# Forget attention: the causal mask added by GpSimd to the row of sums, rows of blocks last to first

**Profile.** One profiled execution on the slowest core, in us unless ns is written; L12 is line 12 of the kernel. 1 busy time (PEld: TensorE's weight loads), 2 busy tenths in 40 slices (PEclk: granted clock), 3 DMA queues, 4 the chain that ended last, 5 costly groups with the idle time before them and its releaser, 6 DMA issues. The chain is left out here.

```text
span 2554.5 us, 37875 instructions
## 1 busy us (share of the span) xinstructions
PE 2360.5 (92%) x14748; PEld 1844.7 (72%) x14748; DVE 1363.7 (53%) x2347; ACT 909.4 (36%) x2015; POOL 563.2 (22%) x432
## 2 busy tenths in 40 slices
PE   5999999999977999879999989999799999999889
PEld 3556666566555677658888868887589989999767
DVE  3555655665564334379996243443355455555554
ACT  3332332333232100033333244555145565555422
POOL 0424432442442000043442010111011101111123
PEclk9999999999988999989999999999899999999889
DMA  7111120111011132123332312220032212222112
GB/s 269 50 47 36 49 63 19 57 57 41 16 50 56 47 116 99 66 66 99 100 99 99 117 34 68 65 67 34 20 95 75 75 50 75 75 75 76 57 51 83
DMA packets 222164, 178.32 MB, mean 70 GB/s; under 512 B 11988, under 2 KB 197059, under 8 KB 218847
## 3 DMA queue, kind: packets, MB, share of 16 engines
q1 hardware_dynamic: 221536, 176.32, 22.1%
q10 hardware_dynamic: 511, 0.37, 0.0%
HBM read 174.57 MB, written 2.10 MB: 69 GB/s over the span
## 5 line engine op out<-in xcount | busy, mean ns | idle before, releaser
L244 PE MATMUL bank<-dsw_slabs_r,dsw_h_high_r 128*128 128x384 f32 x1536 | 402.6, 343 | 5.2 <-ACT dsw_h_fm_r L2312 2.6
L771 PE MATMUL bank<-h_fm,slab_ring 128*128 128x512 f32 (+1 forms) x768 | 303.0, 526 | 9.0 <-DVE inverse_t L1263 6.5
L244 PEld LDWEIGHTS bank<-dsw_slabs_r,dsw_h_high_r 128*128 128x128 f32 x1536 | 272.3, 189 | 14.9 <-issue 8.5
L244 PE MATMUL bank<-dsw_slabs_r,dsw_h_fm_r 128*128 128x384 f32 x768 | 258.3, 336 | 0.0
L771 PEld LDWEIGHTS bank<-h_fm,slab_ring 128*128 128x128 f32 x768 | 136.6, 193 | 102.4 <-issue 88.6
L1761 DVE SCALAR_TENSOR_TENSOR ffn_gated_fm<-ffn_grid,ffn_conv_columns,ffn_gated_fm 128x512 f32<-128x512 f32 x176 | 194.8, 1107 | 7.7 <-ACT ffn_gated_fm L1718 2.2
L244 PE MATMUL bank<-ffn_h_high_r,slab_ring_r 128*128 128x512 f32 x480 | 152.2, 395 | 6.4 <-POOL ffn_h_fm_r L618 3.6
L1809 DVE TENSOR_TENSOR dsw_slabs_r<-dsw_slabs,dsw_slabs_r 128x1536 fp32r<-128x1536 f32 x48 | 84.4, 1758 | 118.2 <-ACT dsw_slabs_r L1804 118.0
L244 PEld LDWEIGHTS bank<-dsw_slabs_r,dsw_h_fm_r 128*128 128x128 f32 x768 | 144.7, 188 | 0.0
L220 DVE CAST slab_ring_r<-slab_ring 128x2048 fp32r<-128x2048 f32 (+1 forms) x32 | 37.0, 1156 | 185.0 <-DMA slab_ring<-in_w_in 66.1
L244 PE MATMUL bank<-fox_slabs_r,fox_h_high_r 128*128 128x384 f32 x512 | 133.7, 342 | 2.0 <-DVE fox_h_fm_r L605 2.0
(11 more groups left out here) (462 smaller groups left out, 5280.6 us busy)
## 6 DMA issues: line engine op xcount, KB each, us to landing
dsw_slabs<-in_dsw_w_in SPq DMA_DIRECT2D x144, 256.0 KB, 4.1
slab_ring<-in_w_in SPq DMA_DIRECT2D x52, 512.0 KB, 3.7
slab_ring<-in_w_ada SPq DMA_DIRECT2D x16, 1024.0 KB, 4.9
fox_slabs<-in_fox_w_in SPq DMA_DIRECT2D x64, 256.0 KB, 4.2
slab_ring<-in_w_up SPq DMA_DIRECT2D x30, 512.0 KB, 4.3
ada_slabs<-in_w_ada SPq DMA_DIRECT2D x4, 2048.0 KB, 14.6
ffn_third_slab<-in_w_up SPq DMA_DIRECT2D x14, 512.0 KB, 4.2
slab_ring<-in_w_down SPq DMA_DIRECT2D x14, 512.0 KB, 4.3
```

The lines of the kernel that those rows point to most:

```text
L244: last = nc.tensor.matmul(o, w[i], a[j], start=start and n == 0, stop=stop and n == 2)
L771: last = nc.tensor.matmul(bank[bk][:, o:o + cols.stop - cols.start], w[:, j, k, :], hT[:, k, cols], start=(k == 0), stop=(k == KT - 1))
```

**Starting point.**

| | before |
|---|---|
| time, median of 3 runs | 2559.32 us (2559.1 to 2567.21) |
| the profiled execution's own time | 2556.26 us |
| span of its profile | 2554.5 us |
| granted TensorE clock, mean | 0.971 |
| PE busy | 2360.5 us (92%) |
| DVE busy | 1363.7 us (53%) |
| ACT busy | 909.4 us (36%) |
| POOL busy | 563.2 us (22%) |

**Computes.**

```python
s = jnp.einsum('bqhd,bkhd->bhqk', qi, k).astype(jnp.float32) * scale
s = s + ci[..., None] - c_k[:, :, None, :]
q_pos = bi * BLOCK + jnp.arange(BLOCK)        # BLOCK = 128
mask = key_pos[None, :] <= q_pos[:, None]
s = jnp.where(mask, s, -jnp.inf)
p = jax.nn.softmax(s, axis=-1).astype(v.dtype)
return jnp.einsum('bhqk,bkhd->bqhd', p, v)
```

**Patch.** The mask products go. Instead, GpSimd adds the mask to a 128-column block of both heads' rows of sums, in place, before VectorE reads them. A masked block is masked for all later readers, so rows are now taken from the last (u = 3) to the first, and block u is masked only when row u+1 has been read. Jobs are (3), (2), (0, 1) in place of (0, 1), (2), (3), and within the last job VectorE and ScalarE take row 1 ahead of row 0.

```diff
-            JOBS = ((0, 1), (2,), (3,))
+            JOBS = ((3,), (2,), (0, 1))
...
+            MASKED = {3: 1, 2: 2, 1: 3, 0: 4}
...
+                f_mk = sem("fox_row_masked")
...
# TensorE, scores(n, j)
                                 for a in range(2):
                                     r = slice(DA * a, DA * a + DA)
-                                    nc.tensor.matmul(sbk[a][:, o:o + w], qkf[r, n % 2, 0, u * P:(u + 1) * P], qkf[r, n % 2, 1, 0:w], start=True, stop=False)
-                                for a in range(2):
-                                    last = nc.tensor.matmul(sbk[a][:, o + u * P:o + w], ident, att[:, 1, :], start=False, stop=True)
+                                    last = nc.tensor.matmul(sbk[a][:, o:o + w], qkf[r, n % 2, 0, u * P:(u + 1) * P], qkf[r, n % 2, 1, 0:w], start=True, stop=True)
...
# ScalarE, exps(n, j)
-                            for u in JOBS[j]:
+                            for u in reversed(JOBS[j]):
...
# GpSimd
+                        def mask_row(n, u):
+                            if u == 3:
+                                pool.wait_ge(f_cs, 2 * n + 2)
+                            else:
+                                pool.wait_ge(f_mx, 8 * n + 2 * (3 - u))
+                            c = crep[:, n % 2, :, u * P:(u + 1) * P]
+                            nc.gpsimd.tensor_tensor(c, c, att[:, 1, :].unsqueeze(1).broadcast_to([P, 2, P]), ALU.add).then_inc(f_mk, 1)
+
                         for n in range(N):
+                            if n >= 1:
+                                mask_row(n - 1, 3)
+                                mask_row(n - 1, 2)
                             pool.wait_ge(f_sm, n + 1)
                             nc.gpsimd.tensor_tensor(ss[:, 1, :], ss[:, 0, :], small[:, 3, :], ALU.add).then_inc(f_rs, 1)
                             pool.wait_ge(f_rs, 2 * n + 1)
                             nc.gpsimd.tensor_tensor(ss[:, 2, :], ss[:, 1, :], half[:, 0:16], ALU.pow).then_inc(f_rs, 1)
+                            if n >= 1:
+                                mask_row(n - 1, 1)
+                                mask_row(n - 1, 0)
+                        for u in (3, 2, 1, 0):
+                            mask_row(N - 1, u)
...
# VectorE, maxima(n, j)
-                            for u in JOBS[j]:
+                            for u in reversed(JOBS[j]):
                                 b = (u * (u + 1)) // 2
                                 o = (b - blocks[j][0]) * P
+                                dve.wait_ge(f_mk, 4 * n + MASKED[u])
```

**Outcome.** Faster: a run takes 0.61% less time than it did.

| | before | after |
|---|---|---|
| time, median of 5 runs of each | 2561.21 us (2559.10 to 2567.21) | 2546.00 us (2542.21 to 2549.72) |
| ratio after / before | | 0.9939, 95% interval 0.9924 to 0.9953 |
| the profiled execution's own time | 2556.26 us | 2548.22 us |
| span of its profile | 2554.5 us | 2546.4 us |
| granted TensorE clock, mean | 0.971 | 0.966 |

The kernel became faster by 15.2 us in the medians, against 18 forecast. The two spans differ by only 8.1 us, because the profiled execution after lost time before the change's stage: its first score product starts at 1563.95 us, 5.8 us later than before (1558.15). The code up to there is the same. One place is the stretch from 64 to 150 us, where the granted clock was 0.98 before and 0.94 after. So the change is read from its own stage.

What follows compares the result with a forecast made beforehand. TensorE's order of work was taken as the limit under the projections; 15.6 us saved there plus 2.5 us net in the last two rounds made 18 us, giving 2541.3 us, range 2536 to 2550.

Steps and rivals of the forecast that it cites:

- TensorE's order is the limit under the projections: Forget attention rounds beside projections: TensorE is busy for all 33.4 us of a stretch, VectorE for 15.2, so TensorE's order limits.
- each of 24 groups of mask products costs 0.65 us: Six rounds with projections: four groups a round removed from TensorE, all on the path, saving 15.6 us.
- The additions hide under the projections: Rounds with projections: TensorE projects about 4 us between one job's maxima and the next scores, covering a GpSimd addition and handoff.
- The last two rounds gain 2.5 us net: Two rounds without projections: lose 5.2 us of mask products, take on GpSimd additions, last job smaller; 2.5 us net for both.
- The strongest way to the other side: All rounds: 32 additions in TensorE's chain cost 29 us against 20.8 saved, ending at 2567 us; slower by over 0.3%: 0.04.

**Why the prediction was right in sum and wrong in the last rounds.**

The main cause of the 15.2 us is the removal of the mask products from TensorE in the six rounds that have projections beside them: they take 33.8 instead of 36.4 us each, 15.3 us in all. In the last two rounds the change gave back 1.3 us in the profiled executions, because TensorE ran there at its lower clock. The forecast of 2541.3 us was 18 us below 2559.32, the median of three runs of the kernel before; five runs gave 2561.21 us, so 1.9 of the 4.7 us between forecast and 2546.00 us lie in that starting point.

- **TensorE's order is the limit under the projections, and each of 24 groups of mask products costs 0.65 us, 15.6 us in all.** Right. The trace gives 15.3 us, or 0.64 us for a group. With the products put back on TensorE, the new order of rows kept and no additions, the rounds were 36.4 us again. The other order, the smaller last job and the longer first one neither gain nor lose anything there.
- **The additions hide under the projections, because TensorE projects for about 4 us between the maxima of one job and the scores of the next.** Right. In the profile before that time is 2.9 us in one place of a round (1670.93 to 1673.79) and 4.9 us in the other (1676.42 to 1681.36). With products and additions both in the kernel, six rounds took 218.4 us, as with the products alone. An addition of 128x256 takes 0.76 us in the mean, where 0.7 had been estimated from half of a 128x512 operation. VectorE waits for an addition only between rows 1 and 0, as foreseen, 8 times, 6.7 us in all. In the six rounds these waits cost nothing.
- **The last two rounds gain 2.5 us net.** Wrong: they lost 1.3 us, from 49.9 to 51.3 us up to the output projection. This is the step that failed, and the 3.8 us between the two figures are nearly the whole difference between the forecast sum, 15.6 + 2.5 us, and the 14.0 us that the stage shows in the traces; the six rounds account for the other 0.3 us. The sum priced mask products, additions and handoffs there by durations at the higher clock, and had no term for the clock. In the profile before, the clock in these rounds was already 0.88 to 0.92 in places. The row used for them showed 0.91 and was read for its busy time only. Before, the clock fell to 1.2 GHz twice while TensorE had work there, for 6.8 us together. After, it fell at 1771.42, just ahead of the second wait of round 8, and stayed there for 30.7 us, in which the same group of products took 2.08 instead of 1.13 us.

These lines from the timelines show it. First before, then after: each time the first two waits in round 8 (in brackets, with what ended them) and the first 512-wide score products behind the fall of the clock. At the higher clock such a group of four takes 1.13 us, as at 1766.96 after.

```profile
1780.23 0.92 PE L1966 MATMUL bank<-fox_qk_fm 64*128 64x384 f32 x4 [1.38 <-DVE fox_stats L2176]
...
1784.19 0.88 PE L1978 MATMUL bank<-squares,fox_scores 128*128 128x128 f32 x6 [1.35 <-DVE fox_scores L2190]
1785.23 2.06 PE L1966 MATMUL bank<-fox_qk_fm 64*128 64x512 f32 x4 [0.16 <-DVE fox_stats L2176]
```

```profile
1766.96 1.13 PE L1968 MATMUL bank<-fox_qk_fm 64*128 64x512 f32 x4
1769.59 0.92 PE L1968 MATMUL bank<-fox_qk_fm 64*128 64x384 f32 x4 [1.50 <-DVE fox_stats L2194]
...
1773.44 1.97 PE L1978 MATMUL bank<-squares,fox_scores 128*128 128x128 f32 x8 [1.88 <-DVE fox_scores L2208]
...
1791.70 2.08 PE L1968 MATMUL bank<-fox_qk_fm 64*128 64x512 f32 x4 [0.78 <-ACT fox_qk_fm L2095]
```

The stretches at the lower clock while TensorE had work, by the view of busy time: before, then after.

```profile
1785.29:1788.70 3.41, 3.41 (x9) 1.68 (x10) 2.26 (x5) 1.40 (x5) 1.08 (x1) 0.50 0.02 5
1805.77:1809.16 3.39, 3.39 (x11) 1.56 (x10) 1.68 (x7) 2.05 (x6) 0.00 (x0) 0.50 0.00 0
```

```profile
1771.42:1802.14 30.72, 23.39 (x109) 14.90 (x110) 14.26 (x45) 12.11 (x33) 6.77 (x7) 0.50 0.09 34
```

That the clock is the cause, and not the additions in the chain, two kernels show. With idle products put into the waits of the last two rounds, the changed kernel's last stretch fell from 51.3 to 46.9 us, and the kernel took 2541.37 us, 4.6 us less in the medians, while TensorE did more. With the mask of these two rounds left out altogether, additions included, the stretch fell by only 0.6 us and kept the clock of 0.64. The kernel before, with the same idle products, took 48.0 us there instead of 49.9. So with idle products in both, the change does save time in these rounds: 1.15 us, of which 0.69 us lie in round 8, where the clock was 0.99 and 1.00. In round 9 the changed kernel still had 7.87 us at a clock of 0.60, so the saving at an equal clock should be larger; the forecast 2.5 us is neither confirmed nor excluded.

The Trainium skill, in "TensorE: Matmul & The Clock Gate", section "What's actually happening", says that the clock is gated by how busy TensorE has recently been. The trace agrees: the same chain of work ran at a clock of 0.64 with the waits left empty and at 0.87 with idle products in them.

What stays open is why the old order keeps most of its clock there and the new one loses it. It is not the missing products: the new order with all products put back on TensorE and no additions fell to a clock of 0.67 and 57.3 us, behind waits of 1.50 and 1.21 us in round 8, no longer together than the 1.38 and 1.35 us of the old order, which kept 0.86 in both of its profiles. Over ten runs that kernel took 2566.73 us, ratio to before 1.0021 (1.0008 to 1.0034), though its six rounds were as long as before. Taking the products away did not lengthen the stretch in the new order: without them, and with the additions, it was 51.3 us. Nor does the order alone fix the loss: the new order with products and additions both did the same TensorE work in 52.0 us at 0.75. Only one or two executions of each kernel were profiled, and the two of the kernel before were among its faster ones.

- **The strongest way to the other side: every addition stands in the chain TensorE waits for, 2567 us.** It did not come about. In the six rounds the additions cost nothing, and in the last two 0.6 us.

**What to carry to other kernels.**

Work taken from an engine that is busy without a gap is worth its start-to-start time, and other engines can take it over for nothing when a few microseconds of that engine's work lie between two uses. Where the same change reaches rounds in which TensorE waits, look at the granted clock of the stretch before summing durations: reordering or emptying it can cost more in clock than the work removed is worth. If a stretch that waits runs at the lower clock, products that nobody reads, placed in the waits, are a cheap trial: in the changed kernel they were worth 4.4 us of the stretch and 4.6 us in the medians. In the kernel before, which had kept most of its clock, they shortened the stretch by 1.9 us, and the time did not change clear of noise (ratio 0.9991, 0.9982 to 1.0001).

**What the runs showed of the hardware that was not expected.**

VectorE's product with the norms (128x1024, both inputs in SBUF) took 1222 to 1226 ns in all rounds before, but 1760 ns in the median after. With the new order of rows and no additions at all it took 1226 ns in the mean. In round 8 of the changed kernel it starts just behind a GpSimd addition:

```profile
1775.72 0.73 POOL L2166 TENSOR_TENSOR gate_rows<-gate_rows,attention_masks 128x256 f32<-128x256 f32 x1
1775.79 1.75 DVE L2226 TENSOR_TENSOR fox_qk_tm<-fox_qk_tm,fox_norm_work 128x1024 f32<-128x1024 f32 x1 [1.46 <-POOL fox_norm_work L2175]
```

Without the additions in that round it took 1.23 us there again:

```profile
1774.78 1.23 DVE L2229 TENSOR_TENSOR fox_qk_tm<-fox_qk_tm,fox_norm_work 128x1024 f32<-128x1024 f32 x1 [1.45 <-POOL fox_norm_work L2177]
```

So 0.73 us of GpSimd work beside it cost VectorE 0.52 us. The Trainium skill, "GPSIMD Engine Reference", section "Key points", says that GpSimd shares its SBUF interfaces with VectorE and contends with its instructions that have two SBUF inputs; the trace agrees, with these numbers. In the time it hardly shows: the six rounds took 218.4 us with the additions and without them, and in the last stretch leaving them out gained 0.6 us in all.
